# Four buffers for the conditioning weights, another tile order in the last block of V, and a norm that goes tile by tile

## Chip, cores and metric

One NeuronCore of one Trainium2 chip. The metric is the device time of one execution, in microseconds; a difference in per cent is against the kernel before.

## What is computed

Two layers over 5 tiles of 128 tokens (tile 0 the prompt, tiles 1 to 4 the sample), width 1024. Per layer, cut to what the change touches:

```python
sh_a, sc_a, g_a, sh_f, sc_f, g_f = ada_modulation(c, p['w_ada'], p['b_ada'])
h = rms_norm(x, p['norm_gain'][0]) * (1.0 + sc_a) + sh_a
mixers = mixer_inputs(h, p)                      # h @ w_in + b_in, then three mixers
mix = concat(outs) @ p['w_out']
x = x + g_a * mix
h = rms_norm(x, p['norm_gain'][1]) * (1.0 + sc_f) + sh_f
x = x + g_f * peer_ffn(h, p['peer_wq'], p['peer_subkeys'], p['peer_u'], p['peer_v'])
```

`peer_ffn` picks experts by top-k over key scores, multiplies h with the rows of U, and sums rows of V with the gated results. For the sample the kernel does U and V as dense loops over 128 blocks of 128 experts.

## The kernel before

Five engines run one program each, ordered by semaphores. One large array in SBUF, AR, is cut by hand into regions (A_X, A_HT, A_P, A_WR, A_MIX and others) that the stages reuse. PSUM is used as four banks that VectorE empties (vbank) and four that ScalarE empties (sbank).

A layer goes through these stages:

1. **Conditioning.** Four slices of w_ada (2.10 MB each) are loaded into three slots at A_WR. TensorE does 8 tiled matmuls and a bias per slice (lines 561 and 563), VectorE copies the result to `ada`, 32 small matmuls (line 582) turn it into columns, and VectorE makes `mod` from them. The first slice waits for `vectors_in`, which counts the rows (a 2.24 MB broadcast), the bias, the norm gains and the states, and for x and the constants.
2. **First norm.** ScalarE squares X (line 1682) and takes the roots, VectorE scales the tiles (line 1000), TensorE transposes them (line 507), and VectorE and ScalarE modulate (lines 1009 and 1692).
3. **w_in** in seven slices (line 601 for the first), the mixers, and chunks of w_ada for the later vectors.
4. **w_out** (line 856) in two halves of 512 columns, tile by tile. VectorE adds each half to X. Behind the second half come the squares, one root over all tiles, the scaling of all tiles, `transposed_norm()` and the modulation into HTF, which lies over X. So x is stored first (line 2067), and both engines wait for that store (`x_spilled`).
5. **Queries** (line 894) and key scores (line 907), then the U loop with the top-k on VectorE.
6. **The V loop**, 128 blocks. SP loads gates, hidden blocks and V four blocks ahead; GpSimd gathers rows of V for the prompt; TensorE sums in all eight PSUM banks, two per tile, tile 1 first. Behind the last block VectorE multiplies each bank with the gate and adds it to XB, bank by bank. Only when TensorE has ended does SP ask for the next layer's conditioning slices (`acc_done`), and only when VectorE has read all eight banks (`acc_read`) may TensorE go on.

SP's order at a layer's begin, cut:

```python
if layer:
    sp.wait_ge(acc_done, 8 * layer)
    for n in range(3):
        load(io["w_ada"][layer, n], KD * 512)
    sp.wait_ge(x_ready, 2 * layer)
...
sp.dma_start(ROWS[:, :], ...).then_inc(vectors_in, 16)
```

Of the kernel before, what the change touches and what calls it, by code (L numbers as in the profile page):

```python
# [13 lines left out]
P = 128  # L14
D = 1024
# [64 lines left out]
A_HTL = A_P  # L80
# [7 lines left out]
A_GG, A_TMP = A_X, A_X + 4096  # L88
A_XB, A_ACC, A_VG, A_OUT = A_HT, 14616, 15640, 15640
A_VR, A_VH, A_VL, A_HWH, A_HWL = 28440, 32536, 36632, 40728, 42776  # L90
WSLOT = 4096

# [106 lines left out]
def hybrid_step(nc, io):  # L199
    with ExitStack() as ctx:  # L200
# [67 lines left out]
        wslot = [AR[:, A_WR + i * WSLOT:A_WR + (i + 1) * WSLOT] for i in range(3)]  # L268
# [8 lines left out]
        WIR = [AR[:, A_WR + i * n:A_WR + (i + 1) * n].rearrange("p (k n) -> p k n", k=KD) for i in range(2)]  # L277
        WIL = [rounded(f"WIL{i}", [KD, IN_W], A_WR + i * n) for i in range(2)]
        WIH = [rounded(f"WIH{i}", [KD, IN_W], A_WR + (2 + i) * n) for i in range(2)]
# [44 lines left out]
        xtmp = AR[:, A_P:A_P + 1024].rearrange("p (s n) -> p s n", s=2)  # L324

        HTF = AR[:, A_X:A_X + KD * N].rearrange("p (k n) -> p k n", k=KD)
# [3 lines left out]
        WQH = [rounded(name, [4, KD, P], at) for name, at in (("WQHX", A_X), ("WQHM", A_MIX))]  # L330
# [9 lines left out]
        o = A_X  # L340
# [45 lines left out]
        slice_in = [sem(f"slice_in{i}") for i in range(3)]  # L386
# [80 lines left out]
        slice_read = []  # L467
# [10 lines left out]
        def _(pe):  # L478
            V = BankWriter(vbank, vec_filled, vec_drained)
            S = BankWriter(sbank, sca_filled, sca_drained)  # L480
            slices = [0, 0, 0]
# [8 lines left out]
            def next_slice():  # L490
                i = n_slice[0] % 3
                n_slice[0] += 1
                slices[i] += 16
                pe.wait_ge(slice_in[i], slices[i])
                return wslot[i]

            def slice_done(w):
                slice_read.append((w.filled.sem, w.filled.n))

            def transposed_norm():  # L500
                for t in range(NT):
                    xn_t.next(pe)
                    for half, W in enumerate((S, V)):
                        ps = W.open(pe)
                        for j in range(4):
                            k = 4 * half + j
                            ins = pe.transpose(ps[:, j * P:(j + 1) * P], MIX[:, t, k * P:(k + 1) * P], ident)
                        W.close(ins)
# [1695 lines left out]
```

## Time and profile before

| | |
|---|---|
| median of 2 runs | 4693.3 us (4693.21 to 4693.39) |
| profiled execution | 4671.8 us |
| its span, first to last instruction | 4670.0 us |
| granted TensorE clock, mean | 0.962 of full speed |

In timelines a line gives start and duration in us, engine, line and operation, what it writes and reads, the count of instructions put together, and in brackets the idle time ahead of it and what ended it. PE is TensorE, DVE VectorE, ACT ScalarE, SPq the queue of SyncE. The clock column is the granted TensorE clock, 1.00 being 2.4 GHz and 0.50 being 1.2 GHz.

### The profile page before, as it was taken

The numbers are of one execution on the slowest core, as the hardware profiler recorded it, in microseconds if no ns is written. First come the engines' busy times: TensorE is split into PE (matmuls) and PEld (weight loads), VectorE is DVE, ScalarE is ACT, GpSimd is POOL, SyncE is SP. The second block draws the span as 40 slices with busy tenths as digits, with TensorE's granted clock in tenths as the row PEclk, the third lists the DMA queues.
The fourth block names the chain that finished last, engine by engine and source line by source line (L and its number), as shares of the span: only waits on it lengthen the run. The fifth ranks groups of instructions, "written<-read, shape, count | busy, mean of one in ns | idle before, by whom it ended". The sixth has DMA issues, their size and how long they took to land.

```text
span 4670.0 us, 62126 instructions
## 1 busy us (share of the span) xinstructions
PE 4489.1 (96%) x22750; PEld 3669.3 (79%) x22750; DVE 2732.4 (59%) x7299; ACT 1339.7 (29%) x2178; POOL 1674.5 (36%) x1543
## 2 busy tenths in 40 slices
PE   6999999999999999999979998999999999999998
PEld 4866588888888888888758664988888888888887
DVE  2865326999511167777638653179995112677776
ACT  2253132222222222222222522222222222222222
POOL 0000000577777377222100000006777774762221
PEclk9978899999999999999989779999999999999999
DMA  5184313333333488888641743133333334888885
GB/s 195 44 296 146 126 37 108 125 120 129 123 124 121 147 309 294 302 291 297 209 155 62 274 146 126 37 121 120 124 125 124 127 120 163 312 296 296 294 290 198
DMA packets 356032, 823.60 MB, mean 176 GB/s; under 512 B 67430, under 2 KB 119174, under 8 KB 349830
## 3 DMA queue, kind: packets, MB, share of 16 engines
q1 hardware_dynamic: 222728, 602.65, 37.2%
q0 software_dynamic: 77824, 134.97, 8.4%
q10 hardware_dynamic: 55296, 83.91, 4.9%
q8 instruction: 69, 1.13, 0.1%
q14 instruction: 115, 0.94, 0.1%
HBM read 655.67 MB, written 165.68 MB: 176 GB/s over the span
## 4 chain that ended last, share of the span: by engine, by line
PE 91%; DVE 3%; DMA 3%; ACT 1%; DVEq 1%; issue 1%; SPq 0%; ACTq 0%
PE sbank L528 10%; PE sbank L527 10%; PE sbank L526 10%; PE sbank L946 5%; PE sbank L949 5%; PE sbank L952 5%; PE vbank L946 5%; PE vbank L952 5%; PE vbank L949 5%; PE vbank L856 3%; PE sbank L535 3%; PE sbank L537 3%; PE sbank L536 3%; DVE AR L992 2%; PE sbank L894 2%; PE vbank L680 1%
## 5 line engine op out<-in xcount | busy, mean ns | idle before, releaser
L1945 POOL DMA_INDIRECT gates<-AR x1024 | 1081.7, 1056 | 1986.0 <-DVEq L1600 1596.5
L528 PE MATMUL sbank<-HTH,UL 128*128 128x512 f32 x2048 | 814.1, 398 | 0.0
L526 PE MATMUL sbank<-HTH,UH 128*128 128x512 f32 x2048 | 799.1, 390 | 13.5 <-DVE UL L992 13.5
L527 PE MATMUL sbank<-HTL,UH 128*128 128x512 f32 x2048 | 803.8, 392 | 0.0
L992 DVE TENSOR_TENSOR UL<-AR,UH 128x1024 fp32r<-128x1024 f32 x256 | 307.7, 1219 | 660.2 <-ACT UH L1699 659.3
L1958 POOL DMA_INDIRECT AR<-in_v,AR x256 | 313.2, 1223 | 670.0 <-DVE AR L1475 631.3
L1908 ACT ACTIVATE VH<-AR 128x1024 fp32r<-128x1024 f32 x256 | 271.1, 1060 | 962.7 <-PE vbank L952 961.9
L526 PEld LDWEIGHTS sbank<-HTH,UH 128*128 128x128 f32 x2048 | 385.9, 188 | 93.5 <-issue 13.9
L527 PEld LDWEIGHTS sbank<-HTL,UH 128*128 128x128 f32 x2048 | 385.5, 188 | 91.0
L528 PEld LDWEIGHTS sbank<-HTH,UL 128*128 128x128 f32 x2048 | 385.2, 188 | 83.8
L1706 ACT ACTIVATE AR<-sbank 128x512 f32<-128x512 f32 x256 | 153.4, 599 | 1008.5 <-PE sbank L528 1008.4
L992 DVE TENSOR_TENSOR HWL<-AR,HWH 128x512 fp32r<-128x512 f32 x256 | 177.3, 693 | 348.6 <-ACT HWH L1915 347.5
L992 DVE TENSOR_TENSOR AR<-AR 128x512 f32<-128x512 f32 (+8 forms) x446 | 343.9, 774 | 43.0 <-issue 12.5
L1951 POOL DMA_INDIRECT AR<-hidden,AR x256 | 278.0, 1086 | 181.3 <-DMA hidden<-GB 103.9
L992 DVE TENSOR_TENSOR VL<-AR,VH 128x1024 fp32r<-128x1024 f32 x256 | 312.0, 1219 | 50.4 <-ACT VH L1908 50.4
L1475 DVE SCALAR_TENSOR_TENSOR AR<-AR 128x1024 f32<-128x1024 f32 x254 | 326.2, 1284 | 24.3 <-issue 0.9
L946 PE MATMUL sbank<-VH,HWH 128*128 128x512 f32 x1024 | 317.3, 391 | 9.5 <-DVE HWL L992 9.5
L949 PE MATMUL sbank<-VL,HWH 128*128 128x512 f32 x1024 | 317.0, 391 | 0.0
L952 PE MATMUL sbank<-VH,HWL 128*128 128x512 f32 x1024 | 317.0, 391 | 0.0
L946 PE MATMUL vbank<-VH,HWH 128*128 128x512 f32 x1024 | 315.5, 389 | 0.0
L949 PE MATMUL vbank<-VL,HWH 128*128 128x512 f32 x1024 | 315.2, 389 | 0.0
L952 PE MATMUL vbank<-VH,HWL 128*128 128x512 f32 x1024 | 315.2, 389 | 0.0
(252 smaller groups left out, 7937.8 us busy)
## 6 DMA issues: line engine op xcount, KB each, us to landing
AR<-in_u SPq DMA_DIRECT2D x256, 512.0 KB, 3.7
AR<-in_v SPq DMA_DIRECT2D x256, 512.0 KB, 4.5
gates<-AR SPq DMA_DIRECT2D x32, 2048.0 KB, 19.2
hidden<-AR ACTq DMA_DIRECT2D x256, 256.0 KB, 2.5
AR<-gates SPq DMA_DIRECT2D x64, 1024.0 KB, 8.7
AR<-hidden SPq DMA_DIRECT2D x256, 256.0 KB, 5.9
AR<-in_w_ada SPq DMA_DIRECT2D x32, 1024.0 KB
AR<-in_w_in SPq DMA_DIRECT2D x14, 1472.0 KB, 6.3
```

What stands on the lines that cost most here:

```text
L526: pe.matmul(ps[:, :], UH[:, b, k, :], HTH[:, k, P:N], start=(k == 0), stop=False)
L527: pe.matmul(ps[:, :], UH[:, b, k, :], HTL[:, k, P:N], start=False, stop=False)
L528: ins = pe.matmul(ps[:, :], UL[:, b, k, :], HTH[:, k, P:N], start=False, stop=(k == KD - 1))
L946: pe.matmul(banks[2 * t + ch][:, :], HWH[:, b, rows], VH[:, b, ch * 512:(ch + 1) * 512], start=first, stop=False)
L949: pe.matmul(banks[2 * t + ch][:, :], HWH[:, b, rows], VL[:, b, ch * 512:(ch + 1) * 512], start=False, stop=False)
L952: ins = pe.matmul(banks[2 * t + ch][:, :], HWL[:, b, rows], VH[:, b, ch * 512:(ch + 1) * 512], start=False, stop=last)
L992: return v.tensor_tensor(out, a, b, op)
L1475: ins = v.scalar_tensor_tensor(ACC, VG[n % NV], hw0[:, n:n + 1], ACC, ALU.mult, ALU.add)
L1908: a.activation(VH[:, b % 4, :], VR[:, b % 4, :], ACT.Copy).then_inc(v_high, 1)
L1945: g.indirect_dma_start(gates_flat.rearrange("(x o) -> x o", o=1), bass.IndirectOffsetOnAxis(ap=slot_of[i][:, c:c + 1], axis=0), gate_of[i] ...
L1951: g.indirect_dma_start(hw0[:, n:n + 1], None, places, bass.IndirectOffsetOnAxis(ap=hidx[:, n:n + 1], axis=0))\
L1958: g.indirect_dma_start(VG[n % NV], None, v_rows, bass.IndirectOffsetOnAxis(ap=eidx[:, n:n + 1], axis=0))\
```

## The change

Conditioning weights get four buffers of their own (`A_ADA`). The first two lie where U's buffers were and are loaded during the V loop, at blocks 104 and 116; the third lies over V's buffers and is loaded when VectorE has used the last of them; the fourth waits for TensorE. To make room, GG, TMP and OUT move to A_P, ACC and VG to A_X, HTF to A_P and HTL to A_X, and w_in's slots change places. Bias, gains, x and slices get semaphores of their own, SP's order at the start is new, and x is loaded in five tiles. The last block of V does tiles 3, 4, 1, 2; VectorE empties the banks in that order and releases TensorE after four; ScalarE squares each tile when it is ready. Behind w_out, squares, root, scaling, transposes and modulation go tile by tile, among the projections, and the first half of two queries comes ahead of tile 4's transposes.

The diff, cut to its core (changed addresses and semaphore declarations, and the signatures of helpers, are left out):

```diff
+A_ADA = (19736, 23832, 28136, 32232)
+TILES_FINAL = (0, 3, 4, 1, 2)
+LAST_ORDER = (2, 3, 0, 1)
...
# TensorE
                 if layer:
-                    pe.wait_ge(acc_read, 8 * layer)
+                    pe.wait_ge(acc_read, 8 * layer - 4)
                 for n in range(ADA_FIRST):
-                    w = next_slice().rearrange("p (k n) -> p k n", k=KD)
+                    pe.wait_ge(ada_in[n], 16 * (layer + 1))
                     if n == 0:
-                        pe.wait_ge(vectors_in, 64 * (layer + 1))
-                        pe.wait_ge(setup_in, 16 * 3)
+                        pe.wait_ge(bias_in, 16 * (layer + 1))
+                        pe.wait_ge(setup_in, 16)
...
+                if layer:
+                    pe.wait_ge(acc_read, 8 * layer)
                 transposed_norm()
...
                 for t in range(NT):
                     V.close(projected(V.open(pe), w, t, rest + first))
-                slice_done(V)
-                transposed_norm()
+                    if t >= 1:
+                        transposed_tile(t - 1)
+                for W in (S, V):
+                    W.landed(pe)
...
-                        after = query(c, w)
+                        if c == 0:
+                            query(0, w, (0,))
+                            query(1, w, (0,))
+                            transposed_tile(NT - 1)
+                            for W in (S, V):
+                                W.landed(pe)
+                        after = query(c, w, (0, 1) if c >= 2 else (1,))
...
-                    for t in range(NT - 1):
+                    for t in LAST_ORDER if last else range(NT - 1):
...
# VectorE, behind w_out
-                        job += 1
-                v.drain().then_inc(x_ready, 1)
-                normed()
-                v.drain()
+                            v.drain()
+                            if t == NT - 1:
+                                v.drain().then_inc(x_ready, 1)
+                            rt_t.next(v)
+                            v.reciprocal(rinv[:, t:t + 1], root[:, t:t + 1])
+                            v.drain()
+                            v.tensor_scalar(MIX[:, t, :], X[:, t, :], rinv[:, t:t + 1], None, ALU.mult).then_inc(xn_ready, 1)
+                            if t >= 1:
+                                modulated(HTF, 1, (t - 1,))
+                modulated(HTF, 1, (NT - 1,))
+                v.drain().then_inc(half_ready, 1)
+
                 v.wait_ge(x_spilled, 16 * (2 * layer + 2))
-                modulated(HTF, 1)
-                v.drain().then_inc(half_ready, 1)
...
-                for i, ps in enumerate(banks):
+                for i in (4, 5, 6, 7, 0, 1, 2, 3):
+                    ps = banks[i]
...
# ScalarE
+            def roots(layer):
+                if layer:
+                    a.wait_ge(acc_done, 8 * layer)
+                for i, t in enumerate(TILES_FINAL):
+                    if layer:
+                        a.wait_ge(x_new, NT * (layer - 1) + i + 1)
+                    else:
+                        a.wait_ge(x_in[i], 16)
+                        t = i
                     a.activation(MIX[:, t, :], X[:, t, :], ACT.Square, accum_out=ssq[:, t:t + 1])
...
-                a.drain()
-                a.activation(root[:, :], ssq[:, :], ACT.Sqrt, bias=eps, scale=1.0 / D).then_inc(roots_ready, 1)
-                a.wait_ge(x_spilled, 16 * (2 * layer + 2))
-                a.wait_ge(xn_ready, NT * (2 * layer + 2))
-                mod_t.next(a)
-                modulated(HTF, 1)
+                    a.drain()
+                    a.activation(root[:, t:t + 1], ssq[:, t:t + 1], ACT.Sqrt, bias=eps, scale=1.0 / D)\
+                        .then_inc(roots_ready, 1)
+                    if t == 0:
+                        mod_t.next(a)
+                    if t >= 1:
+                        modulated(HTF, 1, (t - 1,))
+                queries(0, (0,))
+                queries(1, (0,))
+                modulated(HTF, 1, (NT - 1,))
...
# SP
                 if layer:
 
+                    sp.wait_ge(v_split, NK * layer)
+                    sp.wait_ge(gated_ready, NK * layer)
+                    load_ada(layer, 2)
+                    sp.dma_start(bada, io["b_ada"][layer:layer + 1, 0:2 * D]).then_inc(bias_in, 16)
+                    sp.wait_ge(vrow_used, NK * layer)
                     sp.wait_ge(acc_done, 8 * layer)
-                    for n in range(3):
-                        load(io["w_ada"][layer, n], KD * 512)
+                    load_ada(layer, 3)
+                    load_vectors(layer)
+                else:
+
+                    load_ada(0, 0)
+                    sp.dma_start(CON[:, :], io["consts"]).then_inc(setup_in, 16)
+                    sp.dma_start(bada, io["b_ada"][0:1, 0:2 * D]).then_inc(bias_in, 16)
+                    for n in range(1, 4):
+                        load_ada(0, n)
+                    sp.dma_start(X[:, 0, :], io["x_prompt"]).then_inc(x_in[0], 16)
+                    for t in range(1, NT):
+                        sp.dma_start(X[:, t, :], io["x_sample"][(t - 1) * P:t * P, :]).then_inc(x_in[t], 16)
+                    load_vectors(0)
+                load_in(layer, 0)
+                sp.dma_start(ROWS[:, :], io["rows"][layer:layer + 1, :].broadcast_to([P, N_ROWS])).then_inc(vectors_in, 16)
+                sp.wait_ge(vec_filled, ada_read[layer])
+                load_in(layer, 1)
+                if layer:
                     sp.wait_ge(x_ready, 2 * layer)
...
+                    if layer + 1 < DEPTH and b in (NK - 24, NK - 12):
+                        load_ada(layer + 1, 0 if b == NK - 24 else 1)
```

`load_vectors` issues the gains and the states, `load_in` one slice of w_in, `load_ada` one conditioning slice.

## Rows read from the trace of the kernel before

**Rows 1.** The page, part 4: the chain that ended last, shares of the span.

```profile
PE 91%; DVE 3%; DMA 3%; ACT 1%; DVEq 1%; issue 1%; SPq 0%; ACTq 0%
```

**Rows 2.** Timeline of the start, 0 to 120 us.

```profile
23.41 1.06 ACT L1682 ACTIVATE AR<-AR 128x1024 f32<-128x1024 f32 x1 [20.76 <-DMA AR<-in_x_sample]
...
30.37 3.64 PE L561 MATMUL vbank<-AR,CW 128*32 128x512 f32 x16 [30.37 <-DMA SM<-in_state_m]
...
35.78 3.60 PE L561 MATMUL vbank<-AR,CW 128*32 128x512 f32 x16
...
40.28 1.92 PE L561 MATMUL vbank<-AR,CW 128*32 128x512 f32 x16
...
45.01 2.68 PE L561 MATMUL vbank<-AR,CW 128*32 128x512 f32 x16 [1.83 <-DMA AR<-in_w_ada]
...
67.94 24.97 PE L601 MATMUL vbank<-AR 128*128 128x368 f32 x80 [2.44 <-ACT AR L1692]
```

**Rows 3.** Windows: stretch, sum, busy PE PEld DVE ACT POOL, clock, DMA share, GB/s.

```profile
2160.00:2220.00 60.00, 60.00 (x267) 49.69 (x266) 43.29 (x46) 17.36 (x22) 16.64 (x12) 1.00 0.85 298
12.00:31.00 19.00, 0.63 (x4) 0.23 (x8) 0.72 (x3) 6.88 (x12) 0.00 (x0) 1.00 0.97 394
2331.00:2354.00 23.00, 0.00 (x0) 0.00 (x0) 5.83 (x9) 6.88 (x12) 0.00 (x0) 0.54 0.95 372
```

**Rows 4.** Timeline of the passage from layer 0 to layer 1.

```profile
2328.81 0.68 DVE L992 TENSOR_TENSOR AR<-sbank,GB 128x512 f32<-128x512 f32 x1
...
2330.19 0.68 DVE L992 TENSOR_TENSOR AR<-sbank,GB 128x512 f32<-128x512 f32 x1
...
2354.33 3.64 PE L561 MATMUL vbank<-AR,CW 128*32 128x512 f32 x16 [24.03 <-issue]
...
2374.44 6.99 PE L582 MATMUL vbank<-SM,AR 128*128 128x2 f32 x32 [0.83 <-DVEq L1035]
...
2392.07 8.28 PE L601 MATMUL vbank<-AR 128*128 128x368 f32 x26 [2.31 <-ACT AR L1692]
```

**Rows 5.** Longest pieces of the chain that ended last: start, us, what.

```profile
495.20 5.24 PE vbank L848 x32
...
609.23 8.62 PE sbank L894 x32
...
2330.33 7.89 DMA AR<-in_w_ada
...
2821.42 3.72 PE vbank L848 x32
...
2899.09 7.46 DMA x_kept<-AR
```

**Rows 6.** Timeline behind w_out in layer 0.

```profile
566.09 0.69 DVE L992 TENSOR_TENSOR AR<-vbank,GB 128x512 f32<-128x512 f32 x1 [5.39 <-PE vbank L856]
...
572.95 0.69 DVE L992 TENSOR_TENSOR AR<-vbank,GB 128x512 f32<-128x512 f32 x1 [5.39 <-PE vbank L856]
...
577.09 1.11 PE L507 MATMUL sbank<-CON,AR 128*128 128x128 f32 x4 [4.17 <-DVE AR L1000]
...
581.99 6.46 DVE L1009 TENSOR_SCALAR AR<-vbank,SM 128x128 f32<-128x128 f32 x20 [2.31 <-DMA x_kept<-AR]
582.10 0.60 PE L507 MATMUL sbank<-CON,AR 128*128 128x128 f32 x4
582.54 0.60 PE L507 MATMUL vbank<-CON,AR 128*128 128x128 f32 x4
...
589.14 18.98 PE L894 MATMUL sbank<-AR 128*128 128x320 f32 x64 [4.43 <-ACT AR L1692]
```

**Rows 7.** Timelines in V's loop: SP's last load of gates, VectorE's first use.

```profile
2270.82 0.37 SPq L2088 DMA_DIRECT2D AR<-gates  x1
...
2291.86 0.69 DVE L992 TENSOR_TENSOR AR<-AR 128x512 f32<-128x512 f32 x1 [0.16 <-issue]
```

**Rows 8.** The page, part 6: DMA issues, KB each, us to landing.

```profile
AR<-gates SPq DMA_DIRECT2D x64, 1024.0 KB, 8.7
```

More of the change, by code:

```diff
@@ L385, in hybrid_step @@
         vectors_in = sem("vectors_in")
-        slice_in = [sem(f"slice_in{i}") for i in range(3)]
+        slice_in = [sem(f"slice_in{i}") for i in range(2)]
+        ada_in = [sem(f"ada_in{i}") for i in range(4)]
+        bias_in = sem("bias_in")
+        gain_in = sem("gain_in")
+        x_in = [sem(f"x_in{i}") for i in range(NT)]
+        x_new = sem("x_new")
         cond_in = sem("cond_in")
@@ L480, in _ @@
             S = BankWriter(sbank, sca_filled, sca_drained)
-            slices = [0, 0, 0]
+            slices = [0, 0]
             n_slice = [0]
@@ L494, in next_slice, with transposed_tile @@
                 pe.wait_ge(slice_in[i], slices[i])
-                return wslot[i]
-            def slice_done(w):
-                slice_read.append((w.filled.sem, w.filled.n))
+                return out_slot[i]
+            def transposed_tile(t):
+                xn_t.next(pe)
+                for half, W in enumerate((S, V)):
+                    ps = W.open(pe)
+                    for j in range(4):
+                        k = 4 * half + j
+                        ins = pe.transpose(ps[:, j * P:(j + 1) * P], MIX[:, t, k * P:(k + 1) * P], ident)
+                    W.close(ins)
             def transposed_norm():
                 for t in range(NT):
[L502 to L508, printed above, removed]
+                    transposed_tile(t)
                 for W in (S, V):
@@ L884, in _, with query @@
                 w = None
-                def query(c, w):
+                def query(c, w, halves=(0, 1)):
                     hi, lo = WQH[c // 4 % 2][:, c % 4], WQL[c // 4 % 2][:, c % 4]
-                    for j in range(2):
+                    for j in halves:
                         ps = S.open(pe)[:, 0:HALF]
@@ L1000, in normed, with modulated @@
                     v.tensor_scalar(MIX[:, t, :], X[:, t, :], rinv[:, t:t + 1], None, ALU.mult).then_inc(xn_ready, 1)
-            def modulated(dest, which):
-                for t in range(NT):
+            def modulated(dest, which, tiles=range(NT)):
+                for t in tiles:
                     ps = V.take(v)
@@ L1035, in _ @@
                 v.drain().then_inc(ada_rows, 1)
+                v.wait_ge(gain_in, 16 * (layer + 1))
                 modulation(0)
@@ L1684, in roots, with modulated @@
                 a.activation(root[:, :], ssq[:, :], ACT.Sqrt, bias=eps, scale=1.0 / D).then_inc(roots_ready, 1)
-            def modulated(dest, which):
-                for t in range(NT):
+            def modulated(dest, which, tiles=range(NT)):
+                for t in tiles:
                     ps = S.take(a)
@@ L1857, in _, with queries @@
                                             ACT.Copy))
+                def queries(c, halves=(0, 1)):
+                    for j in halves:
+                        ps = S.take(a)
+                        S.give(a.activation(QT[:, c % 2, j * HALF:(j + 1) * HALF], ps[:, 0:HALF], ACT.Copy))
                 x_t.n += 1
@@ L1870, in _ @@
                 a.activation(HTH[:, :, :], HTF, ACT.Copy).then_inc(turned_ready, 1)
-                def queries(c):
-                    for j in range(2):
-                        ps = S.take(a)
-                        S.give(a.activation(QT[:, c % 2, j * HALF:(j + 1) * HALF], ps[:, 0:HALF], ACT.Copy))
                 for c in range(HC + 1):
@@ L2011, in _ @@
-                sp.dma_start(ROWS[:, :], io["rows"][layer:layer + 1, :].broadcast_to([P, N_ROWS])).then_inc(vectors_in, 16)
-                sp.dma_start(bada, io["b_ada"][layer:layer + 1, 0:2 * D]).then_inc(vectors_in, 16)
-                sp.dma_start(ngain[:, :, :], io["ngain"][layer]).then_inc(vectors_in, 16)
-                sp.dma_start(mstate[:, 1], io["state_m"][layer:layer + 1].broadcast_to([P, 8])).then_inc(vectors_in, 16)
-                for n in range(3 if layer else 2, ADA_FIRST):
-                    load(io["w_ada"][layer, n], KD * 512)
@@ L2027, in _ @@
+                for n in range(2, IN_SLICES):
+                    sp.wait_ge(vec_filled, wi_read[layer][n - 2])
+                    load_in(layer, n)
                 sp.wait_ge(phase_done, 3 * (ph + 1))
```

83 lines of the change are left out of this document (40 added, 43 removed).

## The prediction

> **What bounds the kernel now.** I read the chain that ended last first, then the timeline around each place where the chain leaves TensorE, then windows for clock and DMA rate. TensorE carries 91% of the chain [rows 1], so a change pays only where TensorE waits. The diff touches three kinds of such places: the start, the passage from layer 0 to layer 1, and the norm behind w_out, which comes once per layer.
>
> At the start, ScalarE and VectorE get going at 23.4 us, when the whole of x has landed; TensorE begins the first conditioning slice at 30.37, when the last small vector has landed behind the 2.24 MB broadcast of rows; w_in's first slice starts at 67.94 [rows 2]. DMA moves 394 GB/s meanwhile [rows 3]: bytes ahead of what TensorE needs, not latency, set this.
>
> At the passage, V's last block ends at 2330.3. TensorE then does nothing until 2354.33 and starts w_in at 2392.07 [rows 4]: 61.8 us. In the idle part DMA runs at 372 GB/s [rows 3], moving three conditioning slices of 2.10 MB and the same broadcast, all asked for only at 2330.33 [rows 5].
>
> Behind w_out, the last projection ends at 572.9 and the queries start at 589.14 [rows 6], 16.2 us later. VectorE scales all five tiles only after the last root, and both VectorE and ScalarE then wait for the store of x (7.5 us in both layers, rows 5 show layer 1) before they may write the transposed tiles over X [rows 5, 6].
>
> The profiled execution took 4671.8 us with a span of 4670.0; the runs' median is 4693.3, or 21.5 us above the former. The sum is made against the profile and carried over unchanged.
>
> **Start.** The new queue order is slice 0, constants, bias, slices 1 to 3, x by tiles, small vectors, w_in slice 0, rows. Before, 8.06 MB (two slices, 1.25 MB of constants, 2.62 MB of x) had landed at 23.41 [rows 2]. Slice 3 now closes 9.64 MB; the missing 1.58 MB at 394 GB/s [rows 3] take 4.0 us, so it lands at 27.4. Slice 0 and the constants have landed near 12 (an estimate at the same rate: the constants came 6.7 us before x, near 16.8, and now have one slice less, 5.3 us, ahead). TensorE begins there; slices 0 and 1 cost 5.41 each (30.37 to 35.78 [rows 2]), which ends at 22.9, when slice 2 is in; that one takes 2.9 at full clock (5.41 times 1.92/3.64 [rows 2]) to 5.4. So slice 3 starts between 27.4 and 28.3; I take 27.6. From there to w_in is unchanged: 45.01 to 67.94, 22.9 us [rows 2]. The rest is in by then: x at 27.4 + 6.7 = 34.1, its squares and root some 3 us on, against a need some 12.5 us behind slice 3 (40); w_in slice 0 at about 38.5, needed at 50. W_in starts at 50.5 to 51.2. I take **17.0 us less** (bounds 14, with slices 2 and 3 at half clock, and 17.6). Splitting x into five transfers and giving each its own wait costs nothing on this path, since they have 6 us to spare.
>
> **Passage.** Slices 0 and 1 come during V (blocks 104 and 116), slice 2 and the bias after V's last vector work, long before the end: VectorE is idle there while it waits for the sums. The last block now finishes tiles 3 and 4 first, whose sums lie in the four banks that conditioning needs. VectorE's sequence per bank and its 1.38 us for one (2328.81 to 2330.19) do not change, so the fourth multiplication ends at 2330.19 + 0.68 = 2330.87 [rows 4], and TensorE restarts at about 2330.95 instead of 2354.33. Slice 3 still is asked for at 2330.33; the same first transfer landed 7.89 us later [rows 5], at 2338.2. With the clock at full rate TensorE does four slices of 2.9 us, the fourth from 2339.7, and is through at 2342.7. VectorE ends its epilogue at 2337.1 (five more times 1.38), before that, and has copied the last slice 0.7 us after it. The 32 small matmuls of line 582 took 6.99 us here at half clock [rows 4]; the 32 like them took 5.24 in one layer and 3.72 in the other behind w_out [rows 5]. I take the middle, 5.24: 2348.7. From their end to w_in was 2381.43 to 2392.07, 10.6 us [rows 4], VectorE's work throughout. W_in starts at 2359.3: **32.8 us less**. Bounds: all four slices (5.41) and line 582 (6.99) at half clock give 2371 and 21 us; 3.72 gives 34.3.
> What follows slice 3 in SP's queue, w_in slice 0 (1.51 MB) and the rows (2.24 MB), lands by about 2350 at 372 GB/s. The spill of x moves behind w_in slice 1; its reader comes in w_in's second slice. The squares now wait per tile and end near 2339, before the modulation needs them.
>
> **V's loop.** Two loads of 2.10 MB enter SP's queue there, and all that SP issues behind them (gates, hidden blocks, V) waits for them. TensorE is busy for all of a 60 us stretch at full clock with DMA at 0.85 share, 298 GB/s [rows 3]; the highest rate in these rows is 394. Spare are 96 GB/s, so a load is worked off in 22 us; the loads lie 12 blocks apart, some 65 us (24 matmuls a block, 267 in 60 us: 5.4 us). The delay to a transfer behind it is at most 2.10 MB at 298, 7.0 us. Of the transfers there, the gates are issued at 2270.82 for a block that uses them at 2291.86 [rows 7], and land in 8.7 us [rows 8]: 12.3 us of slack. I cost this at **0**; without that cover 14 us for both loads. The other buffers that change places (GG, TMP, ACC, VG, HTF, HTL, w_in's slots) change no instruction's shape.
>
> **Norm behind w_out.** X is no longer overwritten by the transposed tiles, so the store of x is waited for only ahead of HTL, when it is done. A projection takes 6.86 us (566.09 to 572.95), and a tile's scaled rows come 4.14 us after VectorE takes its sums (572.95 to 577.09) [rows 6], so TensorE finds tile t-1 ready behind projection t and does not wait. It pays 0.9 us per tile for two groups of transposes (0.44 apart at full clock, 582.10 to 582.54 [rows 6]); three of the four fall ahead of the last projection's end P: 2.6 us later. After P, VectorE needs 4.8 us for tile 4's rows and 1.3 for tile 3's modulation (a fifth of the 6.46 [rows 6]), which frees TensorE at P + 5.5; two half queries of 4.31 (8.62 for two [rows 5]) with 1.7 for a clock that fell (18.98 against 17.24 for four [rows 6, 5]) end at P + 15.9; tile 4's transposes and modulation at P + 18.2; two more halves at P + 26.8. Before, the four ended at P + 16.2 + 19.0 = P + 35.2. 35.2 - 26.8 - 2.6 = 5.8 per layer, **11.6 us less** (bounds 5 and 15). VectorE's 5.5 us and ScalarE's 3 us per tile fit into 7.7.
> The transposes between projections run at the clock that the projections left: in [rows 6] four of them went from 1.11 us to 0.60 while transposes were all that TensorE did. The Trainium skill (TensorE: Matmul & The Clock Gate, Part 4: PE-mode transpose) says that transposes do not count as TensorE being busy for its clock; the trace does not agree, since the clock rose during them. By that rule each of the four inserted pairs would cost 0.85 instead of 0.44 per group, 3.3 us per layer, and the sum would be 6.6 us smaller.
>
> The end of the kernel is left as it is: VectorE still has eight banks to do, and the last store follows them.
>
> **Sum.** 17.0 + 32.8 + 11.6 = 61.4: the span becomes 4608.6, the runs 4631.9.
>
> **Rivals.**
> *The clock falls during conditioning.* Its matmuls fill 32 columns each. For it: slice 3 at 45.01, after a wait of 1.83 us, took 2.68 where 1.92 is full rate [rows 2], so the clock fell within it. Against: here only 0.6 us lie between V and slice 0. Price: passage 21 instead of 32.8, 4643.7.
> *V's loop is short of DMA.* If 298 GB/s is near what that mix of short gathers can have, the loads are not hidden and TensorE stands for 14 us: 4646. The Trainium skill (DMA: Bandwidth & Descriptors, Issuing engines are not separate DMA queues) says that transfers of all issuers share the same 16 engines and interleave; no row before has such a load in V's loop.
> *The norm gives nothing,* because each tile's handover among TensorE, VectorE and ScalarE makes TensorE wait: 4643.5. Against it stand 2.7 us of margin per tile.
> *Slower.* If loads make TensorE wait a little in every block from 104 on, the clock can go to half, as rows 2 show after 1.83 us of waiting; a block then costs 5.4 us more. From 12 such blocks on the gain is eaten; all 24 give 4762, 1.5% slower than now. Against: the 12.3 us of slack.
> *The change does not do what it says:* slices 0 to 2 are in, but another wait (bias, the gate of four banks) holds TensorE as long. The bias stands right behind slice 2, 10 us early; 4665.
>
> **Numbers.** Forecast 0.62; clock 0.15; DMA 0.08; norm 0.08; slower 0.03; change idle 0.02; 0.02 for gains beyond all bounds. The forecast's own range is 4626 to 4640; to 8 in 10 it takes in the clock, the DMA and the norm rival: 4625 to 4648. Two per cent are 93.9 us, about what a measurement of this kernel can tell from no change. All cases but freak ones lie within it: faster 0.02, same 0.96, slower 0.02.
>
> **What would show it.** Right: the first conditioning matmul near 12 and near 2331, w_in's first slice near 51 and 29 us behind V's end, no wait on x_kept ahead of the modulations, line numbers of the query between the transposes of tiles 3 and 4, TensorE busy without a gap and at clock 1.00 from block 104 on. Wrong: TensorE idle behind V for over 5 us, conditioning slices at 5.4 us there, VectorE waiting for gates or hidden blocks in V's last 24 blocks, or TensorE waiting for scaled tiles between projections.

## The result, and the profile after

The changed kernel took 4602.1 us (two runs, 4590.75 and 4613.48) against 4693.3 before; the ratio given with the result is 0.9849 [0.9807, 0.9890], which corresponds to 4672.7 us before, near the profiled 4671.8 (the two medians alone would give 0.9806). Forecast were 4631.9 and a range from 4625 to 4648, so the kernel came out 23 us below the low end. All readings below are of the execution profiled after, which took 4613.48 us with a span of 4611.6 and a mean clock of 0.966.

The chain that ended last still is TensorE's, with a little less DMA in it than in [rows 1] (the page, part 4):

```profile
PE 92%; DVE 3%; DMA 2%; ACT 1%; DVEq 1%; issue 0%; SPq 0%; ACTq 0%
```

The start of the changed kernel, beside [rows 2] (timeline, 12 to 48 us):

```profile
12.70 3.64 PE L570 MATMUL vbank<-AR,CW 128*32 128x512 f32 x16 [12.70 <-DVE SM L1034]
...
22.85 1.92 PE L570 MATMUL vbank<-AR,CW 128*32 128x512 f32 x16
...
26.97 1.92 PE L570 MATMUL vbank<-AR,CW 128*32 128x512 f32 x16 [1.22 <-DMA AR<-in_w_ada]
...
28.30 1.06 ACT L1718 ACTIVATE AR<-AR 128x1024 f32<-128x1024 f32 x1 [25.47 <-DMA AR<-in_x_prompt]
...
30.69 5.49 PE L592 MATMUL vbank<-SM,AR 128*128 128x2 f32 x32 [0.83 <-DVEq L1053]
...
38.68 1.06 PE L512 MATMUL vbank<-CON,AR 128*128 128x128 f32 x4
...
42.78 0.60 PE L512 MATMUL sbank<-CON,AR 128*128 128x128 f32 x4
...
47.00 1.17 PE L613 MATMUL vbank<-AR 128*128 128x368 f32 x3 [2.31 <-ACT AR L1728]
```

Conditioning begins 17.7 us earlier, slice 3 now is the one that lands last, and w_in starts at 47.00 instead of 67.94. X's first tile lands at 28.3, 1.3 us after slice 3 has, with TensorE still at work on that slice.

The passage, beside [rows 4] (timeline, 2305 to 2350 us; V's last matmul ends at 2313.66):

```profile
2313.55 0.68 DVE L1011 TENSOR_TENSOR AR<-vbank,GB 128x512 f32<-128x512 f32 x1
...
2313.74 0.33 SPq L2034 DMA_DIRECT2D AR<-in_w_ada  x1
...
2314.28 1.92 PE L570 MATMUL vbank<-AR,CW 128*32 128x512 f32 x16 [0.63 <-DVE AR L1011]
...
2322.76 1.92 PE L570 MATMUL vbank<-AR,CW 128*32 128x512 f32 x16
...
2326.48 4.24 PE L592 MATMUL vbank<-SM,AR 128*128 128x2 f32 x32 [0.83 <-DVEq L1053]
...
2334.93 1.06 PE L512 MATMUL vbank<-CON,AR 128*128 128x128 f32 x4
...
2336.51 0.60 PE L512 MATMUL vbank<-CON,AR 128*128 128x128 f32 x4
...
2341.38 8.89 PE L613 MATMUL vbank<-AR 128*128 128x368 f32 x28 [2.53 <-ACT AR L1728]
```

TensorE stands 0.63 us between V and the next layer, not 24.03. All four slices run at full rate (1.92 us each), and slice 3, asked for only at 2313.74, is not waited for; in the second profile of this kernel TensorE waits 0.77 us for it, so it lands just about in time. W_in starts 27.7 us behind V's end instead of 61.8.

Behind w_out in layer 0, beside [rows 6] (timeline, 519 to 604 us):

```profile
541.24 0.60 PE L512 MATMUL sbank<-CON,AR 128*128 128x128 f32 x4
541.67 0.60 PE L512 MATMUL vbank<-CON,AR 128*128 128x128 f32 x4
542.11 7.03 PE L868 MATMUL vbank<-AR 128*128 128x512 f32 x16
...
570.09 11.32 PE L907 MATMUL sbank<-AR 128*128 128x320 f32 x32 [4.59 <-issue]
581.25 0.60 PE L512 MATMUL sbank<-CON,AR 128*128 128x128 f32 x4
...
583.79 8.85 PE L907 MATMUL sbank<-AR 128*128 128x320 f32 x32 [1.51 <-ACT AR L1728]
592.48 1.28 PE L920 MATMUL sbank<-AR 128*128 128x128 f32 x10
```

Transposes (L512) lie between projections (L868) without a gap. The last projection ends at 564.63 and the first key scores begin at 592.48, 27.9 us later; before it was 35.0 (572.91 to 607.95). In exchange w_out itself takes 75.4 us from its first matmul to its last instead of 72.6, for the transposes that lie in it.

### The profile page after: what moved, and what is told of

Read it like the earlier page. It is cut to its first block, busy times and chain, and to the rows that moved or that the text cites. A ratio compares the mean times of both kernels' runs of the same rounds, so it can differ in the third digit from the quotient of the medians.

```text
span 4611.6 us, 62176 instructions
## 1 busy us (share of the span) xinstructions
PE 4481.6 (97%) x22750; PEld 3663.4 (79%) x22750; DVE 2733.7 (59%) x7307; ACT 1342.4 (29%) x2186; POOL 1674.7 (36%) x1543
## 4 chain that ended last, share of the span: by engine, by line
PE 92%; DVE 3%; DMA 2%; ACT 1%; DVEq 1%; issue 0%; SPq 0%; ACTq 0%
PE sbank L537 10%; PE sbank L536 10%; PE sbank L535 10%; PE sbank L965 5%; PE sbank L968 5%; PE vbank L965 5%; PE sbank L971 5%; PE vbank L968 5%; PE vbank L971 5%; PE vbank L868 3%; PE sbank L544 3%; PE sbank L546 3%; PE sbank L545 3%; DVE AR L1011 2%; PE sbank L907 2%; PE vbank L692 1%
```

## Where the time went, over all profiled executions

The stages, cut at the first matmul of each (microseconds; lines of w_in, query-key transposes, key products, w_out, key scores and U, and V's last end). "Norm" is from the first w_out matmul to the first key scores, "U, V" from the first U matmul to V's end, both for layers 0 and 1. "Att+mLSTM" is the time from the first query-key transpose to the first w_out matmul, summed over both layers, "half" what of it the clock records of the trace give at half rate, and "rest" the span less that sum:

```
execution     start  passage  norm           U, V             att+mLSTM   half    rest
before         67.9     61.8  107.6  107.5   1595.8  1595.8       531.8  210.9  4138.2
before_again   65.4     63.2  108.0  109.0   1596.2  1596.3       526.7  199.7  4142.0
after          47.0     27.7  103.2  101.2   1594.7  1596.7       536.9  228.3  4074.7
after_again    47.1     30.2  103.1  103.2   1595.2  1595.4       531.6  211.3  4078.4
before_fill    68.1     62.6  108.0  107.6   1596.0  1595.6       496.1   99.4  4140.4
after_fill     51.1     27.7  103.4  102.6   1594.8  1595.2       499.9  109.7  4080.0
x_passage      47.0     37.9  102.8  102.9   1595.3  1595.2       534.9  217.5  4085.2
x_order        47.9     37.9  102.2  105.1   1595.3  1594.8       533.2  229.4  4088.0
x_norm         48.7     28.0  102.3  104.0   1595.9  1596.4       535.0  216.1  4078.2
x_start        60.1     29.0  101.3  102.6   1595.2  1595.3       533.7  218.0  4085.8
x_v4           48.0     30.5  101.2  102.7   1596.6  1595.3       519.5  183.2  4079.7
x_v2           47.3     30.6  103.1  102.7   1679.0  1595.1       528.7  204.4  4160.5
after_fill2    47.5     29.0  103.1  103.2   1595.2  1594.7       511.1   92.2  4077.0
```

Two things are seen at once. Attention and mLSTM, which the change does not touch, differ between executions of the same kernel, and with them the time at half clock: 49.8 us of it in layer 0's attention (152.9 us long) in the first trace of before, 27.6 (142.6 us) in the second. And once these two stages are taken off, what is left hardly scatters: 4138.2 and 4142.0 before, 4074.7 and 4078.4 after. Their means differ by 63.6 us, where the forecast's sum was 61.4.

The scatter's place can be seen in windows of layer 0's attention, 20 us each, leaving out the stage's first 20 us (the columns are those of [rows 3]). Before, its second profile, after, and after's second:

```profile
255.12:275.12 20.00, 20.00 (x80) 12.54 (x79) 13.78 (x65) 9.72 (x33) 0.00 (x0) 0.50 1.03 379
275.12:295.12 20.00, 20.00 (x78) 13.26 (x78) 9.68 (x40) 9.00 (x24) 0.00 (x0) 0.50 1.03 381
```
```profile
252.40:272.40 20.00, 20.00 (x82) 11.86 (x80) 13.59 (x62) 10.00 (x36) 0.00 (x0) 0.55 1.03 379
272.40:292.40 20.00, 19.99 (x148) 14.54 (x146) 16.97 (x69) 14.43 (x40) 0.00 (x0) 1.00 1.03 381
```
```profile
234.16:254.16 20.00, 20.00 (x79) 12.46 (x79) 13.88 (x66) 9.71 (x33) 0.00 (x0) 0.50 1.03 379
254.16:274.16 20.00, 20.00 (x79) 13.26 (x77) 9.67 (x40) 8.99 (x24) 0.00 (x0) 0.50 1.03 382
274.16:294.16 20.00, 20.00 (x80) 14.58 (x79) 8.81 (x34) 7.05 (x18) 0.00 (x0) 0.50 1.03 380
```
```profile
234.18:254.18 20.00, 20.00 (x77) 12.52 (x79) 13.54 (x62) 9.99 (x34) 0.00 (x0) 0.50 1.03 379
254.18:274.18 20.00, 20.00 (x81) 13.66 (x77) 10.40 (x41) 7.94 (x22) 0.00 (x0) 0.50 1.03 382
274.18:294.18 20.00, 20.00 (x113) 14.42 (x114) 11.66 (x48) 9.85 (x25) 0.00 (x0) 0.72 1.03 380
```

TensorE is busy in every one of these windows (20.00 of 20), DMA moves the same 380 GB/s, and the clock differs: with 0.50 some 80 matmuls get done in 20 us, with 1.00 some 150. How long the half clock lasts, one window or three, differs between executions of one and the same kernel. In the 20 us ahead of the windows TensorE was busy for only 16.9 to 17.7 us, and the clock fell there.

## Experiments

**The two kernels again.** No edit; on one chip, the changed one timed in five rounds beside fifteen runs of the kernel before.

> The changed kernel once more, with several timed executions. Theory A (the edits give about 65 us at the start, the passage and the two norms, as in the two traces; what lies beyond that is the time for which TensorE's clock stays at half in the attention stage, different from one execution to the next in either kernel): times of both kernels scatter over some 20 us or more, the mean difference is near 65, and in this trace w_in's first slice starts near 47, the passage takes near 28, while the stage from w_in to w_out takes anything from 430 to 442 us. Theory B (the edits also shorten the mixers' stages themselves): the difference stays near 80 to 90 in every pair, and w_in to w_out is shorter than before by 10 us or more per layer.

> The kernel before once more, for a second trace. Theory A: the stage from w_in's first slice to w_out's first matmul differs from the 432.5 and 433.1 us of the first trace by several us in at least one layer, with a longer or shorter stretch at half clock in attention; the start (67.9), the passage (61.8) and the norms stay within 1 us. Theory B: it stays within 1 us of 432.5 and 433.1.

Measured: 4606.1 (4596.9 to 4616.3) against 4672.0 (4656.5 to 4685.6), ratio 0.9858 [0.9834, 0.9883]; the kernel before, profiled again, took 4670.5. The difference is 65.9 us, as theory A had it, and it lies in the three places that the table shows: with the means of the two traces of each kernel, 19.6 at the start, 33.5 at the passage, and 10.7 in the two norms (5.3 each), 63.8 together. Two runs had put the difference at 91; what was above some 65 was the draw of the base and of the runs. W_in to w_out took 426.1 and 435.9 us in the second trace of before, against 432.5 and 433.1 in the first, as theory A had it. Its narrower figures were missed: that trace's start is 2.6 us shorter, its passage 1.4 and one norm 1.5 us longer than in the first; and in the second trace of the changed kernel the passage took 30.2 us and one of the two stages from w_in to w_out 428.0.

**Fillers in attention.** Matmuls whose result nothing reads, put where TensorE waits at the end of w_in's stage and in the first two rounds of attention, in both kernels:

```diff
+            def filler(ps, n, cols=512):
+                for _ in range(n):
+                    pe.matmul(ps[:, 0:cols], ident, CON[:, 0:cols], start=True, stop=True)
...
+                filler(S.open(pe), 7)
                 barrier()
...
                 def turn(u):
+                    if u < 2:
+                        filler(S.open(pe), 1, 256)
...
                     nb = c_keys(cu[u][0]) // P
+                    if u < 2:
+                        filler(S.open(pe), 2 - u)
```

> The changed kernel with matmuls added that nothing reads: seven where TensorE waits for the end of w_in's stage, and one or two ahead of the first waits of the attention stage, so that TensorE has less idle time there. Theory A: the clock stays at full through attention, w_in to w_out takes about 415 us in both layers, the total falls by 20 to 45 us against the changed kernel, and the scatter shrinks. If the half clock there were not due to those waits, the stage keeps its half-clock stretch and the total is the same or a few us longer.

> The kernel before with the same added matmuls. Theory A: it gains as much in attention as the changed kernel does with them, and the changed kernel with them is 60 to 68 us faster than this one, with little scatter. Theory B: the distance between the two is 80 to 90 us.

Measured: 4601.9 (4581.7 to 4617.6) for the changed kernel with fillers, 4657.1 (4636.0 to 4684.5) for the one before, whose ratio to itself without them is 0.9973 [0.9951, 0.9995]. In the profiled executions the two stages took 496 and 500 us with 99 and 110 us at half clock, against 527 to 537 with 200 to 228. So the time at half clock is what these stages' length goes by: between after and after_fill 37.0 us of length went with 118.6 us of half clock. But the timed runs are as far apart as without fillers (36 and 48 us), and their medians are only 4 and 15 us lower. The profiled executions were among the fastest of their runs (4581.7 and 4638.3). The filled waits do not hold the clock reliably, and the two kernels with fillers lie 55 us apart, not 60 to 68; both parts of the expectation were missed.

**Fillers in the mLSTM stage as well.**

```diff
+                    if i in (0, 4, 14):
+                        filler(S.open(pe), 6 if i == 0 else 4)
                     ac_t[i % 2].next(pe)
...
+                    if u == 0:
+                        filler(S.open(pe), 2)
                     mp_t.next(pe)
```

> The changed kernel with unread filler matmuls in the waits of attention, as in the run with fillers before, and also in the mLSTM stage: two ahead of the first wait for products, six ahead of the first late chunk, four ahead of the chunks 4 and 14 (0.45 us each at full clock). Nothing reads their results. Theory A (what is left of the scatter and some 30 us of the time come from half clock in these two stages, and filling the waits keeps the clock up): attention and mLSTM together, 532 to 537 us in the changed kernel's profiles, fall to 470 to 500, and the median of the time to 4570 to 4595, below the changed kernel's 4606.1. Theory B (the clock falls in these stages without any wait of TensorE, so that filling waits cannot hold it): 510 to 540 us there, the median at 4595 to 4615, and runs as far apart as before, 20 to 35 us.

Measured: 4593.6 (4590.1 to 4612.5) against 4668.1 (eight runs), ratio 0.9853 [0.9831, 0.9875], which can't be told from the changed kernel's 0.9858. Half clock in the two stages fell to 92 us, but they still took 511: 120.3 us in layer 0's mLSTM stage with 47.8 at half, where the execution profiled after had 110.8 with 51.2. The stages' time and the runs' distance (22 us) are theory B's; the median lies 1.4 us inside theory A's range. Yet the clock was held better than theory B allows: its mean was 0.977 to 0.981 in all five runs, against 0.967 to 0.971 in the changed kernel's five. Part of what that gave must have gone into the added matmuls themselves (an estimate: 32 in the mLSTM stages of both layers at 0.45 us are 14 us); how much is not shown. No version here beats the changed kernel by more than its scatter.

**The passage without the loads in V's loop (x_passage).**

```diff
-                    load_ada(layer, 3)
+                    for n in (0, 1, 3):
+                        load_ada(layer, n)
...
-                    if layer + 1 < DEPTH and b in (NK - 24, NK - 12):
-                        load_ada(layer + 1, 0 if b == NK - 24 else 1)
```

> The changed kernel with the two loads in V's loop moved back: slices 0, 1 and 3 are all asked for when TensorE has ended V; slice 2 still comes early. The first transfer behind V landed 7.9 us after it was asked for in the kernel before, and 372 GB/s give 5.6 us for each further slice, so slice 3 lands 19 us behind V's end. One slice (2.9), the copy (0.8) and the 14.9 us that the changed kernel needed from the small matmuls to w_in follow. Theory A (early loads carry the gain at the passage): V's end to w_in 38 to 41 us instead of 27.7 to 30.2; V's loop stays at 1595 to 1597 us from the first U matmul, since the loads cost it nothing. Theory B (something else behind V holds TensorE anyway): 27.7 to 30.2. Theory C (the loads do cost V's loop): U and V in layer 0 take 1581 to 1590.

Measured: 37.9 us from V's end to w_in, and U and V at 1595.3. The timeline (V ends at 2311.11):

```profile
2319.50 3.45 PE L570 MATMUL vbank<-AR,CW 128*32 128x512 f32 x16 [8.39 <-issue]
...
2324.35 1.93 PE L570 MATMUL vbank<-AR,CW 128*32 128x512 f32 x16 [0.42 <-DMA AR<-in_w_ada]
...
2349.05 4.37 PE L613 MATMUL vbank<-AR 128*128 128x368 f32 x8 [2.97 <-ACT AR L1728]
```

TensorE stands 8.39 us for slice 0, and the clock falls in the wait: the slice takes 3.45 instead of 1.92. Theory A holds, 0.1 us below its range. The early loads of slices 0 and 1 are worth 8 to 10 us, and they cost V's loop nothing.

**The last block in the old order (x_order).**

```diff
-TILES_FINAL = (0, 3, 4, 1, 2)
-LAST_ORDER = (2, 3, 0, 1)
+TILES_FINAL = (0, 1, 2, 3, 4)
+LAST_ORDER = (0, 1, 2, 3)
...
-                    pe.wait_ge(acc_read, 8 * layer - 4)
+                    pe.wait_ge(acc_read, 8 * layer)
...
-                for i in (4, 5, 6, 7, 0, 1, 2, 3):
+                for i in range(8):
```

> The changed kernel with the last block of V in the old order (tiles 1, 2, 3, 4), VectorE's banks in the old order, and TensorE released only after all eight. VectorE is then 6.1 us behind V's end when the eighth bank is read (four more banks of 1.38 us and one multiplication). Theory A (the order matters beside the loads): conditioning starts 6.1 us behind V's end instead of 0.6, and V's end to w_in is 33 us if the clock stays at full rate over that wait, up to 46 if it falls to half for all four slices; I take 38. Theory B (slice 3, which lands 8 us behind V's end, or the squares set the end of the passage anyway): 27.7 to 30.2.

Measured: 37.9 us, as theory A had it. The timeline (V ends at 2302.86):

```profile
2309.03 3.64 PE L570 MATMUL vbank<-AR,CW 128*32 128x512 f32 x16 [6.18 <-DVE AR L1011]
...
2318.93 1.92 PE L570 MATMUL vbank<-AR,CW 128*32 128x512 f32 x16
...
2340.78 4.71 PE L613 MATMUL vbank<-AR 128*128 128x368 f32 x9 [2.94 <-ACT AR L1728]
```

The wait for all eight banks is 6.18 us long, and two of the four slices run at half clock behind it. The order, with the earlier release of TensorE that it allows, is worth as much as the loads, 8 to 10 us.

The two make 16 to 20 of the 33 us of the passage; what carries the rest was not undone in any run, but the traces show where it lies. In the kernel before (its chain, then SP's queue in its timeline):

```profile
2338.22 16.11 issue
...
2337.26 0.33 SPq L2011 DMA_DIRECT2D AR<-in_rows  x1
```

Slice 0 had landed at 2338.22, and TensorE began it only 16.1 us later, since `vectors_in` also counts the rows, the bias and the small vectors. SP asks for these at 2337.26 and after, when VectorE is through with x, and not at 2330.33 as the forecast says. In x_passage slice 0 is asked for as late as in the kernel before, but TensorE starts on it 8.39 us behind V's end instead of 24.03, as soon as it has landed. So some 15.6 us of the wait went with the semaphores of their own and the place of the bias ahead of the rows. The fourth buffer took away the wait for slice 3 besides, 1.94 and 5.46 us in the two traces of before. The prices overlap and need not add up to 33.

**The start in the old order of loads (x_start).**

```diff
                     load_ada(0, 0)
+                    load_ada(0, 1)
                     sp.dma_start(CON[:, :], io["consts"]).then_inc(setup_in, 16)
-                    sp.dma_start(bada, io["b_ada"][0:1, 0:2 * D]).then_inc(bias_in, 16)
-                    for n in range(1, 4):
-                        load_ada(0, n)
...
+                    sp.dma_start(ROWS[:, :], io["rows"][0:1, :].broadcast_to([P, N_ROWS])).then_inc(vectors_in, 16)
+                    sp.dma_start(bada, io["b_ada"][0:1, 0:2 * D]).then_inc(bias_in, 16)
                     load_vectors(0)
+                    load_ada(0, 2)
+                    load_ada(0, 3)
                 load_in(layer, 0)
```

> The changed kernel with SP's order of before at the start: slices 0 and 1, constants, x, the broadcast of rows, bias and small vectors, slices 2 and 3, w_in. Buffers and separate semaphores stay. Theory A (the order of the bytes sets the start): the bias lands behind x and the rows, so conditioning begins near 30 us instead of 12.6; slice 3 lands near 40; w_in starts at 60 to 64 us instead of 47.0. Theory B (separate buffers and semaphores are what counts): conditioning begins well before 20 us and w_in at 47 to 52. In both, the rest of the kernel less its attention and mLSTM stages is unchanged.

Measured: conditioning from 28.97, w_in at 60.10, as theory A had it. Timeline of the start:

```profile
28.97 3.26 PE L570 MATMUL vbank<-AR,CW 128*32 128x512 f32 x16 [28.97 <-DMA AR<-in_b_ada]
...
40.06 1.92 PE L570 MATMUL vbank<-AR,CW 128*32 128x512 f32 x16 [1.20 <-DMA AR<-in_w_ada]
...
60.10 4.26 PE L613 MATMUL vbank<-AR 128*128 128x368 f32 x13 [2.31 <-ACT AR L1728]
```

The order alone carries 13.1 us. Of the other 5 to 8 us, 5.0 and 5.7 come from slice 3, which no longer waits for a slot: it is worked on at 40.06, against 45.01 in [rows 2] and 45.76 in the second trace of before, where SP asked for it only at about 36 us. Slice 2 had a slot from the start in either kernel. What is left in the first trace of before, 2.9 us behind slice 3, is the half clock in it and in the small matmuls.

**The norm over all tiles at once, at the new addresses (x_norm).**

```diff
                     V.close(projected(V.open(pe), w, t, rest + first))
-                    if t >= 1:
-                        transposed_tile(t - 1)
-                for W in (S, V):
-                    W.landed(pe)
+                transposed_norm()
...
-                        if c == 0:
-                            query(0, w, (0,))
-                            query(1, w, (0,))
-                            transposed_tile(NT - 1)
...
-                        after = query(c, w, (0, 1) if c >= 2 else (1,))
+                        after = query(c, w)
...
# VectorE
+                v.drain().then_inc(x_ready, 1)
+                normed()
+                v.drain()
+                modulated(HTF, 1)
                 v.drain().then_inc(half_ready, 1)
```

(ScalarE's part is undone in the same way.)

> The changed kernel with the norm behind w_out over all tiles at once, as before, and the queries whole; the new addresses stay, so that the transposed tiles do not lie over X and no engine waits for the store of x before it modulates. From the first w_out matmul to the first key scores the kernel before took 107.5 to 109.0 us, the changed one 101.2 to 103.2. Theory A (the missing wait for the store is most of the gain): 103.5 to 105.5. Theory B (doing it tile by tile is the gain): 107 to 109.

Measured: 102.3 and 104.0 us, where the changed kernel has 101.2 to 103.2. The timeline in layer 0 (the last projection ends at 554.02):

```profile
558.19 1.12 PE L512 MATMUL sbank<-CON,AR 128*128 128x128 f32 x4 [4.17 <-DVE AR L1010]
...
567.96 17.49 PE L904 MATMUL sbank<-AR 128*128 128x320 f32 x64 [2.91 <-ACT AR L1713]
585.29 1.28 PE L917 MATMUL sbank<-AR 128*128 128x128 f32 x10
```

Key scores begin 31.3 us behind the last projection: 3.7 less than before, from addresses alone, because no engine waits for the store of x any more (queries begin at 13.9 instead of 16.2 us, and the four half queries, behind a shorter wait and at full clock, take 17.5 instead of 19.0). Going tile by tile brings that to 27.9, another 3.4, but w_out then takes 75.4 us where it took 71.1 in this run and 72.6 in the first trace of before. Over the whole stage the two traces of before have 108.0 us on average, this run 103.2, and the two of the changed kernel 102.7: 4.8 us per layer come with the addresses and the dropped wait, 0.5 with the tile order. That 0.5 lies within the scatter, since x_order, whose norm is the changed kernel's, has 102.2 and 105.1. So theory A holds, and more strongly than it was put.

**More loads in V's loop (x_v4, x_v2).** In layer 0, blocks 16 to 96, one more load of 2.10 MB every fourth block, and then every second:

```diff
+                    if layer == 0 and 16 <= b <= 96 and b % 4 == 0:
+                        n = b // 4 % 2
+                        more[n] += 16
+                        if more[n] > 16:
+                            sp.wait_ge(more_in[n], more[n] - 16)
+                        sp.dma_start(ada_slot[n], io["w_ada"][1, n]).then_inc(more_in[n], 16)
```

> The changed kernel with 21 more loads of 2.10 MB in layer 0's V loop, one in every fourth block from 16 to 96, into the two buffers whose true contents come later; nothing reads them, and each waits only for the load before it in the same buffer. Four blocks take 21.6 us and move 6.44 MB at the 298 GB/s of the kernel before, so with the extra load the queues have to carry 8.54 MB, or 395 GB/s, which is the highest rate in the forecast's rows. Theory A (96 GB/s are spare in this loop): the first U matmul to V's end stays at 1595 to 1600 us in layer 0, and TensorE stays without gaps. Theory B (298 GB/s is near what this mix of loads and gathers can have): each load costs its own 7.0 us, 147 us in all, so 1740 us.

> The same with 41 more loads of 2.10 MB, one in every second block from 16 to 96; nothing reads them. Two blocks (10.8 us, 3.22 MB) would have to carry 5.32 MB, or 493 GB/s, above every rate that any window has shown. Theory A (the loop has 96 GB/s to spare and no more): at 394 to 427 GB/s two blocks take 12.5 to 13.5 us, so the first U matmul to V's end in layer 0 grows by 70 to 110 us, to 1665 to 1705; TensorE then waits in every block, and its clock may fall and add more. Theory B (298 GB/s is the limit): 41 times 7.0 us, 287 us, so 1880. Theory C (loads are hidden whatever their number): 1595 to 1600.

Measured: U and V in layer 0 take 1596.6 us with 21 loads more, and 1679.0 with 41. The same stretch of the loop in the changed kernel, with 21 and with 41 more loads (windows):

```profile
1766.72:2306.72 540.00, 540.00 (x2384) 447.11 (x2384) 382.34 (x401) 153.62 (x195) 176.51 (x143) 1.00 0.83 292
```
```profile
1907.55:1967.55 60.00, 60.00 (x267) 49.67 (x266) 43.22 (x46) 17.36 (x22) 16.63 (x12) 1.00 1.03 408
...
1757.55:2297.55 540.00, 540.00 (x2385) 447.11 (x2384) 383.07 (x402) 153.61 (x195) 177.46 (x143) 1.00 0.95 362
```
```profile
1765.72:2305.72 540.00, 488.29 (x2039) 394.42 (x2038) 331.73 (x352) 135.81 (x173) 152.68 (x134) 0.96 1.01 400
```

With 21 loads the queues are full in the 60 us shown (1.03, 408 GB/s), and TensorE still has no gap: 540.00 of 540. With 41 they stay at 400 GB/s, TensorE stands for 52 us of 540 and its clock falls to a mean of 0.96. The loop grows by 83 us, 2.0 per load, as theory A said (70 to 110). So 298 GB/s was what the loop asked for, not what it could have, and with these loads the cover runs out near 400. The Trainium skill (DMA: Bandwidth & Descriptors, Issuing engines are not separate DMA queues) says that transfers of all issuers share the same engines and interleave. These runs agree: the gathers of V that GpSimd issues land after 7.0 us (median) in the changed kernel, 8.0 with SP's 21 more loads and 10.0 with 41. SP's own loads of V, which stand in the queue behind the added ones, land after 4.6, 8.3 and 20.0 us; the first delay is hidden by asking four blocks ahead, the last is not.

## Why the prediction was wrong, by its own steps

**The base, and the range: the step that failed.** "The sum is made against the profile and carried over unchanged" added the 21.5 us between the profiled execution and the median of two runs to the forecast. Those two runs were a high draw: 24 more timed runs of the kernel before on two chips lie between 4656.5 and 4685.6, and the two large sets of them have medians of 4672.0 and 4668.1, at the profiled 4671.8 and not at 4693.3. By the same sum from 4671.8 the forecast would have been 4610.4, against 4606.1 in five rounds. Of the remaining 8 us to the 4602.1 of two runs, 2.4 are the terms' (63.8 against 61.4); the rest lies within the scatter of the changed kernel's runs (4590.8 to 4616.3). And the range was made from the edits' unknown costs alone; it had no term for executions that differ by 20 to 30 us through the clock in stages that no edit touches. Moved down by the 21.5 us, it would have begun at 4603.5, still above the measured median. That the sum of the terms came within 4% is partly luck: the start was put 2.6 us too low and the norms 0.9 too high. Why the first two runs lay above all the later ones stays open: a chip, or its hour, were not told apart.

**Start: too small, 17.0 forecast, 18.3 to 20.9 measured.** Right: slice 3 is the last slice to land (26.9; 27.4 forecast), x and the rest are in time. Wrong: "from there to w_in is unchanged, 22.9 us". It took 20.0. The 22.9 held half-clock work of that one execution (slice 3 at 2.68 us, the small matmuls at 6.99 where the changed kernel took 5.49); the kernel before, profiled again, needed 19.6 (45.76 to 65.37). The bounds let slices 2 and 3 vary, but not what follows them.

**Passage: right in size and in the path behind V,** 32.8 forecast, 34.1 and 33.0 from the traces' pairs. Misread was when the rows were asked for before (2337.26, not 2330.33); and in the last 16 of the 24 us TensorE waited for rows and vectors, with slice 0 in. TensorE restarts 0.63 us behind V's end (0.65 forecast); the small matmuls took 4.24 where the middle of three rows was 5.24, and the stretch behind them 10.66 where 10.6 was carried over. The clock did not fall in conditioning in either trace, so that rival is out for this order; x_order and x_passage show that it does fall when a wait of 6 or 8 us is put back.

**V's loop: right,** nothing lost, and the estimate of 96 GB/s to spare was tested up to its limit. The rivals "short of DMA" and "slower" are out; what the latter feared (waits, and a clock that falls) appears only at 41 extra loads.

**Norm: nearly right in sum, by luck, and wrong in its parts.** 5.8 per layer forecast, 5.3 measured. The transposes lie between projections without a wait, and cost 0.44 us per group (541.24 to 541.67) as taken. The two half queries began 5.46 us behind the last projection (the forecast's 5.5, though its 4.8 and 1.3 add up to 6.1) and took 11.32 us where 10.3 were forecast. But the text worked the gain out as one piece of tile-by-tile order; by the stages' means 4.8 of the 5.3 come from moving HTF off X, which leaves some 0.5 for everything else that this part of the change does. The rival "the norm gives nothing" is out all the same: its waits at the handovers are not seen between the projections, and the stage did get shorter.

The clock also rose during back-to-back transposes again: at the start of the changed kernel, where TensorE did nothing else from 37.77 us until w_in, a group took 1.06 us at 38.68 and 0.60 from 42.78 on. The Trainium skill (TensorE: Matmul & The Clock Gate, Part 4: PE-mode transpose) says that transposes do not count as TensorE being busy for its clock, the rule weighed in the forecast. These lines do not agree with it.

**A change of under two per cent,** to which the forecast gave 0.96, is what was measured: the ratio's interval lies at 1.1 to 1.9% faster.

## What to carry to other kernels

Compare stage by stage before comparing totals: here the total scatters by 30 us, the rest without two stages by 4, and the sum of the edits' terms was right to 4% while the predicted total missed by 30 us. A base is a draw too, so when the profiled execution and two timed runs differ, the range must reach to both. Before crediting a restructuring with a gain, ask whether a moved buffer beside it removes the same wait alone. And look at what a shared semaphore counts: here a slice that had landed waited 16 us for transfers of which its matmuls needed only the bias.

## What was not expected of the hardware

In attention TensorE's clock was at half for 27 to 78 us of each layer's stage in all executions without fillers while TensorE was busy for all but 0.4 to 1.5 us of that time, and how long it stayed differed between executions of one kernel; filling the waits ahead of it shortened this in three profiled executions (to between 0 and 20.5 us), and did not make the timed runs agree better. V's loop kept its full pace with DMA engines at 408 GB/s, above the 394 that had been the highest of the rows read before.
